# One decoder layer on eight cores: the dot products of seven gathered tiles go to TensorE, and repeated rows of the first expert table are not gathered

## The diff under test

Seven tiles of the first group, u(0, 0) to u(0, 6), are no longer used by VectorE. TensorE transposes each in four quarters (16 transposes of 128x128), ScalarE copies each quarter from PSUM over the tile in the ring, and TensorE multiplies it with the tokens, so that the products of these 896 rows with all 32 tokens are known. One more matmul for each tile brings them to a partition for each row. A pair whose expert is among these 896 rows then need not gather it, if it is in one of the other 9 tiles of the first group or in the second group and if it is among at most four such rows of its partition: its index is put beyond the table, and its product is fetched from the known ones by a matmul with a 0/1 matrix and picked out by VectorE. GpSimd computes the indices of the second group (spare_old) and takes over part of the sharing lists of the second table. ScalarE takes over the multiplication of the routes with the shares. The count of sharers is over 16 columns instead of 512. The diff, cut to its core:

```diff
@@ -50,8 +50,17 @@
 SLOTS = 16
 IN_FLIGHT = 5
 SHARES = 4
-NAMED_BANKS = ((4, 7, 6, 4), (4, 7, 5, 6))
+
+BY_TOKEN = 7
+BY_ROW = TOPK - BY_TOKEN
+TURN_BANKS = (7, 6)
+TOKEN_BANK = 4
+PRODUCT_BANK = 5
+FETCH_BANKS = ((4, 5), (7, 6))
+NAMED_BANKS = ((4, 7, 6, 4), (7, 6, 7, 6))
 COUNT_BANK = 6
+PLACED_BEFORE = (11, 12)
+TO_WHOLE = 12582912.0
 PARTNER_BANKS = (7, 5)
 SPREAD_BANKS = (5, 7)
...
@@ -244,8 +286,10 @@
                 eng.wait_ge(tile_used, before + 1)
                 return
             m = before - WEIGHT_TILES
-            if m < 2 * TOPK:
-                eng.wait_ge(dotted, m + 1)
+            if m < BY_TOKEN:
+                eng.wait_ge(multiplied, m + 1)
+            elif m < 2 * TOPK:
+                eng.wait_ge(dotted, m + 1 - BY_TOKEN)
             else:
                 eng.wait_ge(summed, m - 2 * TOPK + 1)
...
@@ -288,18 +333,62 @@
                 pool.iota(count, [[1, TOPK * OWN]], base=0, channel_multiplier=0,
                           allow_small_or_imprecise_dtypes=True).then_inc(spots_known, 1)
 
+                def pool_chain(instruction):
+                    pool_step_at[0] += 1
+                    instruction.then_inc(pool_step, 1)
+                    pool.wait_ge(pool_step, pool_step_at[0])
+
+                pool_step_at = [0]
+
+                def split_keys(keys, share, same, places):
+
+                    for r in range(SHARES):
+                        nc.gpsimd.tensor_scalar(same[:, r, :], keys, share[:, r:r + 1], None, ALU.is_equal)
+                    ahead, whole = share_spare[:, 0, :], share_spare[:, 1, :]
+                    pool_chain(nc.gpsimd.tensor_scalar(ahead, share, 1.0 / P, -(P - 1) / (2.0 * P), ALU.mult, ALU.add))
+                    pool_chain(nc.gpsimd.tensor_scalar(ahead, ahead, TO_WHOLE, None, ALU.add))
+                    pool_chain(nc.gpsimd.tensor_scalar(places[:, 0, :], ahead, TO_WHOLE, -1.0, ALU.subtract, ALU.mult))
+                    pool_chain(nc.gpsimd.tensor_scalar(whole, places[:, 0, :], -float(P), None, ALU.mult))
+                    nc.gpsimd.tensor_tensor(places[:, 1, :], whole, share, ALU.subtract)
+                    return nc.gpsimd.tensor_scalar(places[:, 2, :], places[:, 0, :], float(OWN), TOKEN_AHEAD,
+                                                   ALU.mult, ALU.subtract)
+
+                def place_shares(i):
+
+                    pool.wait_ge(keys_found, i)
+                    pool_chain(nc.gpsimd.tensor_scalar(share_key[:, 0, :], top_key[:, 0:SHARES], 0.5, None, ALU.max))
+                    nc.gpsimd.tensor_scalar(alone[i], key, share_key[:, 0, SHARES - 1:SHARES], None, ALU.is_lt)
+                    split_keys(key, share_key[:, 0, :], same_key[i], share_f[i]).then_inc(shares_found, 1)
+
+                def spare_old():
+
+                    pool.wait_ge(old_keys_found, 1)
+                    pool_chain(nc.gpsimd.tensor_scalar(old_share, old_top[:, 0:SHARES], 0.5, None, ALU.max))
+                    pool_chain(nc.gpsimd.tensor_scalar(spared_by[1], old_key, old_share[:, SHARES - 1:SHARES], None, ALU.is_ge))
+                    pool_chain(nc.gpsimd.tensor_scalar(old_alone, spared_by[1], float(NK * NK), None, ALU.mult))
+                    pool_chain(nc.gpsimd.tensor_tensor(old_alone, old_alone, idx_f[:, 1, :], ALU.add))
+                    pool_chain(nc.gpsimd.tensor_copy(idx[:, 1, :], old_alone))
+                    pool_chain(split_keys(old_key, old_share, old_same, old_f))
+                    nc.gpsimd.tensor_scalar(columns[1], old_f[:, 2, :], -1.0, None, ALU.mult).then_inc(spared, 1)
+
                 for g in range(2):
                     for k in range(TOPK):
-                        if k % HALF == 0:
-                            pool.wait_ge(idx_ready, 2 * g + k // HALF + 1)
+                        if g == 1 and k in PLACED_BEFORE:
+                            place_shares(1 + PLACED_BEFORE.index(k))
+                        if g == 0 and k == 0:
+                            pool.wait_ge(idx_ready, 1)
+                        elif g == 0 and k == BY_TOKEN:
+                            pool.wait_ge(spared, 1)
+                        elif g == 1 and k == 0:
+                            spare_old()
                         n = u_tile(g, k)
                         free_slot(pool, n)
                         if g == 0 and k >= IN_FLIGHT:
                             wait_landed(pool, u_tile(0, k - IN_FLIGHT))
                         pool.indirect_dma_start(
                             ring[:, slot(n), :], None, expert_u,
-                            bass.IndirectOffsetOnAxis(ap=idx[:, g, k:k + 1], axis=0))\
-                            .then_inc(gathered[slot(n)], 16)
+                            bass.IndirectOffsetOnAxis(ap=idx[:, g, k:k + 1], axis=0),
+                            bounds_check=last_expert, oob_is_err=False).then_inc(gathered[slot(n)], 16)
                 for g in range(2):
                     pool.wait_ge(v_idx_ready, g + 1)
                     for k in range(TOPK):
...
@@ -505,12 +596,83 @@
                     last.then_inc(s_done, 1)
 
 
+                def turn_quarter(i, j):
+
+                    done = 4 * i + j
+                    if done >= 2:
+                        pe.wait_ge(turn_copied, done - 1)
+                    u = ring[:, slot(u_tile(0, i)), :]
+                    for b in range(4):
+                        last = nc.tensor.transpose(ps[:, TURN_BANKS[j % 2], b * P:(b + 1) * P],
+                                                   u[:, (4 * j + b) * P:(4 * j + b + 1) * P], ident)
+                    last.then_inc(tile_turned, 1)
+
+                def multiply_quarter(i, j):
+
+                    pe.wait_ge(turn_copied, 4 * i + j + 1)
+                    u = ring[:, slot(u_tile(0, i)), :]
+                    for b in range(4):
+                        last = nc.tensor.matmul(ps[b * OWN:(b + 1) * OWN, TOKEN_BANK, i % 2 * P:(i % 2 + 1) * P],
+                                                xn2T[:, b, j * OWN:(j + 1) * OWN], u[:, (4 * j + b) * P:(4 * j + b + 1) * P],
+                                                start=j == 0, stop=j == 3, skip_group_check=True)
+                    if j == 3:
+                        last.then_inc(multiplied, 1)
+
+                def by_row(i):
+
+                    pe.wait_ge(token_copied, i + 1)
+                    nc.tensor.matmul(ps[:, PRODUCT_BANK, i * OWN:(i + 1) * OWN], by_token[:, i % 2, :], same_token[:, 0:OWN],
+                                     start=True, stop=True).then_inc(product_done, 1)
+
+                def multiply_tiles(first, end):
+
+                    for i in range(first, end):
+                        wait_landed(pe, u_tile(0, i))
+                        if i >= 2:
+                            pe.wait_ge(token_copied, i - 1)
+                        for j in range(4):
+                            turn_quarter(i, j)
+                            if j == 1 and i > first:
+                                by_row(i - 1)
+                            if j:
+                                multiply_quarter(i, j - 1)
+                        multiply_quarter(i, 3)
+                    by_row(end - 1)
+
                 pe.wait_ge(names_copied, 4)
                 pe.wait_ge(s_copied, 2)
+                multiply_tiles(0, 3)
                 for i in range(4):
                     name_quarter(1, i)
-
-                pe.wait_ge(names_copied, 5)
+                pe.wait_ge(names_copied, 8)
+                multiply_tiles(3, BY_TOKEN)
+
+                def name_hosts(i, hosts):
+
+                    pe.wait_ge(turn_copied, 4 * BY_TOKEN)
+                    for q in range(SHARES):
+                        last = nc.tensor.matmul(ps[:, TURN_BANKS[i], q * P:(q + 1) * P], hosts[:, 1, q:q + 1].broadcast_to([P, P]),
+                                                ident, start=True, stop=True)
+                    last.then_inc(hosts_named, 1)
+
+                def fetch(i):
+
+                    pe.wait_ge(picks_ready, i + 1)
+                    for q in range(SHARES):
+                        at = q % 2 * BY_TOKEN * OWN
+                        last = nc.tensor.matmul(ps[:, FETCH_BANKS[i][q // 2], at:at + BY_TOKEN * OWN], picks[:, q, :], known,
+                                                start=True, stop=True)
+                    last.then_inc(fetch_done, 1)
+
+                name_hosts(0, share_f[0])
+                pe.wait_ge(spared, 2)
+                name_hosts(1, old_f)
+                pe.wait_ge(known_copied, 1)
+                pe.wait_ge(products_read, 1)
+                fetch(0)
+                fetch(1)
+
+                pe.wait_ge(fetch_read, 1)
                 nc.tensor.matmul(ps[:, 4, :], ident, x1, start=True, stop=False, skip_group_check=True)
...
@@ -660,6 +822,27 @@
                         nc.scalar.activation(named[g][:, i * BLOCK:(i + 1) * BLOCK], ps[:, NAMED_BANKS[g][i], :], ACT.Copy)\
                             .then_inc(names_copied, 1)
 
```

(188 more changed lines are left out.)

30 lines of the change are left out of this document (22 added, 8 removed).

## The program it belongs to

```python
def peer_ffn(xn, w_query, sub_keys_1, sub_keys_2, expert_u, expert_v):
    q = (xf @ w_query).reshape(t, 8, 256)                 # 8 heads for each token
    s1, s2 = q[..., :128] . sub_keys_1, q[..., 128:] . sub_keys_2
    v1, i1 = top_k(s1, 16); v2, i2 = top_k(s2, 16)
    cand = v1[..., :, None] + v2[..., None, :]
    sc, ci = top_k(cand, 16)
    idx = i1[ci // 16] * 128 + i2[ci % 16]                # 16 of 16384 experts for each token and head
    gate = softmax(sc)
    u = take(expert_u, idx)                               # rows of 2048 float32
    act = gelu(einsum('td,thkd->thk', x, u))
    vv = take(expert_v, idx)
    return einsum('thk,thkd->td', gate * act, vv)
```

## Where the time went without the edit

| | before |
|---|---|
| median of 3 runs | 465.94 us (465.44 to 467.33) |
| span in the profiled execution, slowest core | 464.4 us (cores 461.6 to 464.4) |
| TensorE matmul busy | 283.6 us, 61% |
| VectorE busy | 156.9 us, 34% |
| ScalarE busy | 57.7 us, 12% |
| GpSimd busy | 68.2 us, 15% |
| DMA | 152.13 MB, mean 328 GB/s |
| TensorE 266 to 465 us | granted clock between 0.5 and 1.0 in stretches of 10 us |

### Profiler output for the unedited kernel

One profiled execution on the slowest core, in us unless ns is written; L12 is line 12 of the kernel. 1 busy time (PEld: TensorE's weight loads), 2 busy tenths in 40 slices (PEclk: granted clock), 3 DMA queues, 4 the chain that ended last, 5 costly groups with the idle time before them and its releaser, 6 DMA issues.

```text
span 464.4 us, 4873 instructions; the slowest of 8 cores (461.6 to 464.4 us)
## 1 busy us (share of the span) xinstructions
PE 283.6 (61%) x1740; PEld 118.9 (26%) x1740; DVE 156.9 (34%) x339; ACT 57.7 (12%) x98; POOL 68.2 (15%) x76
## 2 busy tenths in 40 slices
PE   0499879656956566557547657324305476698674
PEld 0396344111822122101013225123102122132011
DVE  0323111000401000000020074779999899940001
ACT  3421210000001000200000003006022150001000
POOL 2100000000000000000000012334413243457100
PEclk9999899999975655565657567557655597979657
DMA  7999999999999999999999999999999999999991
GB/s 215 334 339 346 337 339 346 343 308 338 344 345 341 350 347 316 334 339 346 344 344 342 344 310 339 339 341 335 349 343 343 320 342 329 337 339 341 335 316 64
DMA packets 22639, 152.13 MB, mean 328 GB/s; under 512 B 3768, under 2 KB 4024, under 8 KB 4156
## 3 DMA queue, kind: packets, MB, share of 16 engines
q1 hardware_dynamic: 13104, 94.51, 60.2%
q0 software_dynamic: 9216, 56.86, 36.2%
q10 hardware_dynamic: 296, 0.45, 0.4%
HBM read 161.80 MB, written 0.26 MB: 349 GB/s over the span
## 4 chain that ended last, share of the span: by engine, by line
SPq 34%; DMA 23%; issue 14%; DVE 13%; PE 12%; ACT 1%; DVEq 1%; POOL 0%; POOLq 0%; ACTq 0%
SPq L261 34%; DMA ring<-weights 15%; DMA ring<-expert_v,v_idx 6%; DVE xnT L925 5%; PE ps L362 3%; DVE x_nat L933 3%; DMA x_nat<-x_window 2%; PE ps L327 2%; PE ps L577 2%; PE ps L352 1%; PE ps L479 1%; PE ps L525 1%; ACT x_nat L601 0%; PE ps L342 0%; PE ps L369 0%
## 5 line engine op out<-in xcount | busy, mean ns | idle before, releaser
L327 PE MATMUL ps<-ring,xnT 128*32 128x256 f32 (+1 forms) x512 | 67.3, 552 | 32.2 <-DMA ring<-weights 32.2
L925 DVE SCALAR_TENSOR_TENSOR xnT<-ring,ps 128x2048 f32<-128x2048 f32 x32 | 71.3, 2283 | 0.2 <-DVE x_nat L916 0.2
L299 POOL DMA_INDIRECT ring<-expert_u,idx x32 | 30.2, 943 | 208.7 <-DVE idx L885 151.7
L577 PE MATMUL ps<-ring,x_nat 128*32 128x512 f32 x256 | 40.8, 750 | 16.1 <-DMA ring<-expert_v,v_idx 15.1
L327 PEld LDWEIGHTS ps<-ring,xnT 128*32 128x32 f32 (+1 forms) x512 | 23.9, 139 | 75.3 <-issue 72.6
L455 PE MATMUL ps<-ring,mixT 128*32 128x512 f32 x128 | 29.1, 996 | 19.5 <-DMA ring<-weights 17.9
L308 POOL DMA_INDIRECT ring<-expert_v,v_idx x32 | 32.4, 1013 | 35.8 <-DVE xnT L925 22.7
L327 PE MATMUL ps<-ring,work 128*32 128x256 f32 x256 | 24.0, 521 | 15.0 <-DMA ring<-weights 15.0
L533 PE MATMUL ps<-work,rows 128*128 128x512 f32 x8 | 6.6, 1004 | 23.4 <-DVE x_nat L969 23.4
L577 PEld LDWEIGHTS ps<-ring,x_nat 128*32 128x32 f32 x256 | 7.6, 119 | 47.8 <-issue 47.7
L479 PE MATMUL ps<-ident_twice,x_nat 128*128 128x128 f32 x64 | 11.4, 356 | 11.4 <-DVE idx L885 11.4
(11 more groups left out here) (249 smaller groups left out, 284.9 us busy)
## 6 DMA issues: line engine op xcount, KB each, us to landing
ring<-weights SPq DMA_DIRECT2D x88, 1024.0 KB, 33.5
x_nat<-x_window SPq DMA_DIRECT2D x2, 1024.0 KB, 9.8
ring<-expert_u,idx POOLq DMA_INDIRECT x32, 18.8
ring<-expert_v,v_idx POOLq DMA_INDIRECT x32, 17.7
smalls<-small ACTq DMA_DIRECT2D x1, 297.5 KB, 8.4
out<-work SPq DMA_DIRECT2D x1, 128.0 KB, 1.7
out<-work ACTq DMA_DIRECT2D x1, 128.0 KB, 1.8
sxT<-gains ACTq DMA_DIRECT2D x1, 18.0 KB
```

The lines of the kernel that those rows point to most:

```text
L299: pool.indirect_dma_start(ring[:, slot(n), :], None, expert_u, bass.IndirectOffsetOnAxis(ap=idx[:, g, k:k + 1], axis=0))\
L327: last = nc.tensor.matmul(ps[g * rows_of:(g + 1) * rows_of, bank, 0:width], lhs(k, g), w[:, kk * 1024 + g * width:kk * 1024 + (g + 1) * wi ...
L577: last = nc.tensor.matmul(ps[b * OWN:(b + 1) * OWN, 4, :], spread[:, g, k, :], v[:, b * BLOCK:(b + 1) * BLOCK], start=False, stop=g == 1 a ...
L925: nc.vector.scalar_tensor_tensor(out=products[k % 2], in0=u, scalar=1.0, in1=x_rep, op0=ALU.mult, op1=ALU.mult, accum_out=dots[:, g, k:k + ...
```

## A guess before measuring

Transfers were taken to bound the kernel where the change acts, at about 340 GB/s. From 465.9 us, 10 us off for skipped rows and 2 us added for queue gaps gave 458 us, range 450 to 468.

## Timing with the edit

Change in run time: +3.4%.

The changed kernel took 482.66 us (median of 4 runs, 479.97 to 485.56) against 466.63 us before in the same comparison (465.44 to 468.85). The ratio is 1.0335, with a 95% interval of 1.0294 to 1.0377: slower by 16 us, where 8 us less were forecast. The ratio and its interval leave out runs in which the cores of one half of the chip took longer at a lower granted clock (the one of 485.56 us is such a run); the medians are of all runs.

A forecast was written before the change was run, and what follows sets the result against it.

The forecast's parts named there:

- the queue stays fed: Gather queue: with DMA engines busy nine tenths or more at about 340 GB/s, bytes removed count, if the queue stays fed.
- VectorE gets through 9 us earlier: VectorE: loses seven dots, 16 us, gains about 9 us of work; second table's last indices, at 411 us, some 9 us earlier.
- the 2 us charged for gaps in the queue: Gather queue: 2 us added for gaps near 345 us, when slots are wanted, and behind GpSimd's chain for second-group indices.
- The charge for the work itself: VectorE: about 9 us of added searching and fetching, set against seven dots of 2.28 us removed.
- The term of the skipped rows: First table's gathers: 550 rows or 4.5 MB skipped, 13 us at 340 GB/s, taken as 10 us for uneven skips.
- TensorE's tiles: TensorE and ScalarE: 5 to 6 us a tile, seven tiles and the naming between them ending near 345 us.
- The rival: TensorE-to-fetch chain: nearer 8 us a tile, late slots, indices delayed some 15 us beyond saved bytes, 469 us; slower 0.17.

## Afterwards

### Why the change made the kernel slower, and where the prediction failed

**The main cause.** The change gave GpSimd the job of working out the sharing lists for the second table and put the first list into its instruction stream ahead of the gather of tile 11 of the second group. Ahead of it stand the gathers of tiles 5 and 6, which need ring slots still in use by TensorE for the last two of its seven tiles. GpSimd had the keys, its input, at 331.4 us and started the list at 351.1 us; VectorE, which must not overwrite the keys, stood still for 20.6 us (14.1 to 22.2 us over the eight cores). The first indices of the second table came at 389.2 instead of 366.6 us and the last at 427.3 instead of 409.0 us (core 0 in both), and the DMA engines, busy all the way before, were busy 15% of the time between 380 and 390 us. With the first list moved ahead of tile 5, and nothing else changed, the kernel took 466.33 us, 0.9998 times the time of the kernel before (0.9984 to 1.0012), where the changed kernel took 1.0335 times. With both lists back on VectorE it took 465.05 us (0.9979). The whole loss of 16 us was the order of one engine's instructions. The Trainium skill, in "Trainium Architecture — The Big Picture", section "Inside one NeuronCore", says that each engine has its own instruction stream and that the engines synchronize only through semaphores; the trace agrees, and shows its price, since a list that needed 4 us came 20 us after its keys, behind gathers that it had nothing to do with.

**What bounds the kernel.** The prediction said that transfers do, busy nine tenths or more of nearly every slice at about 340 GB/s, and that what counts is the bytes and whether the queue stays fed. The first half is right for the kernel before, and the second names what went wrong. The failure was in judging that the queue would stay fed.

**The failed step: VectorE gets through 9 us earlier.** The prediction took seven dots away from VectorE (16 us), added 9 us of searching and fetching, and let the last indices of the second table come 9 us earlier, at about 402 us instead of 411. Its own two terms give 7 us, not 9. What failed is that it counted VectorE's work and none of its waits on other engines. The diff makes VectorE's last search wait for a list on GpSimd, and GpSimd's list wait for its place among the gathers; the 2 us charged for gaps in the queue were for the slots that TensorE gives back and for the chain ahead of the second group's first gather. In place of 9 us earlier the last indices came 18 us later on core 0.

Even without the stop the step was wrong: with both lists on VectorE the last indices came at 410.4 us against 409.0 us before. The charge for the work itself was right: the search in the short table took 3.1 us and reading and fetching products 5.6 us, 8.7 us together. But 4.0 us of waits for TensorE stand between reading and fetching, and 4.9 us of waits for tiles not yet landed ahead of them. And only six of the seven dots stood after VectorE's choice of the second group's experts, in the stretch that the last indices end (13 us at 2.2 us each). Work and waits make 17.6 us against these 13; that the indices were only 1.4 us late means that 2 to 3 us came back elsewhere, most likely from the shorter count of sharers and the work given to ScalarE, which no run separates.

**The term of the skipped rows was too large.** The prediction put 550 rows and 4.5 MB, and took 10 of the 13 us that they make at 340 GB/s. A core's queue moved 1.56 to 1.97 MB less, 190 to 240 rows of 8 KB, which is 4.6 to 5.8 us at 340 GB/s. The estimate took the second table, which skips about ten rows of twelve allowed for each partition, as a measure; but a row of the first table can be skipped only for one of the 896 rows of seven tiles, which is the likely reason and was not tested. And little of this came back: against a kernel that gathers every row, skipping was worth 1.1 us with the list ahead of tile 5 and 2.7 us with the lists on VectorE. A part of the remainder is a pause of the transfers between 410 and 420 us, around the last indices: with the lists on VectorE the DMA share there was 0.81 in the mean of the cores with the rows skipped, and 0.96 with all rows gathered, which is 1.5 us. Fewer bytes bring the queue to the place sooner where it has to wait for VectorE.

**TensorE's tiles: the end came as forecast, in part by luck.** Forecast were 5 to 6 us a tile and an end near 345 us. On core 0 the second, third and fifth took 4.6 to 4.8 us each, quicker than forecast, the sixth 7.8 and the seventh 6.0 us, and the end was at 344.5 us; on the other cores it was between 335.4 and 344.5 us. In the sixth tile TensorE was first busy only 56% of the time at a granted clock of 0.99, and then had a clock of 0.50 from 335 to 340 us. On the four cores with such a slow tile VectorE stood still for 20.5 to 22.2 us, on the four others, whose last three tiles took 4.6 to 4.8 us, for 14.1 to 17.1 us.

**The rival was half right, and priced too low.** The strongest way to a slower kernel was put as TensorE at 8 us a tile, slots given back late and indices delayed by 15 us beyond what the saved bytes pay, for 469 us. As it stands that delay gives 465.9 + 15 = 481 us and not 469. The indices did come 18 us late and the kernel took 482.66 us, but not because the chain of tiles was slow by itself: with the list moved ahead of tile 5 there were tiles as slow (8.5 us for one on core 1), and the time was that of the kernel before. The late slots did harm through the list that stood behind them.

**What stays open.** How long VectorE stands still (14 to 22 us in the changed kernel) follows when TensorE gives back its last two slots; why TensorE and ScalarE waited longer for each other in one of the tiles on some cores, on core 0 before the clock fell, is open. With the list ahead of tile 8 instead of tile 11 the kernel took 479.48 us, 1.0269 times the kernel before and 3.1 us less than as changed; this is less sure than the others, for the two intervals overlap, but on every core the list started 3.8 to 3.9 us sooner after TensorE's last tile.

### What to carry to other kernels

When work is moved to an engine that also issues transfers, list what stands ahead of it in that engine's stream and when each of those instructions is let go; the cost of the moved work is its place, not its length. Before counting saved bytes or saved engine time as gain, find the next point at which the queue must wait for an index: saved bytes bring it there sooner, and here only 1.1 to 2.7 us of some 5 us were left at the end because the index did not come sooner too. Work that is taken from an engine is worth nothing while its replacement adds as much work and waiting to the same engine's path.

### What the runs showed of the hardware

A row that the gather skips still leaves a packet. The gather queue counted 9216 packets in every kernel, while its bytes changed, and on core 0 the packets under 512 B rose from 3866 before (56.06 MB in the gather queue) to 4076 (54.34 MB): 210 more, as many as 1.72 MB are rows of 8 KB. The time of these small packets was not measured by itself.

Four fp32 transposes of 128x128 on TensorE took 0.66 us at a granted clock of 1.00 (at 307.39 us) and 1.12 us at 0.50 (at 335.15 us), both on core 0 of the changed kernel.
